# Output of a decoder layer: four VectorE operations into a contiguous tile, two stores of 2064-byte rows

### What does this kernel compute?

```python
def layer(x, ...):
    ...
    x = x + rms_norm(mixed, g_mix_post)
    f, conv_state = conv_ffn(rms_norm(x, g_ffn_pre), conv_prefix, w_up, conv_w, conv_b, w_down)
    x = x + rms_norm(f, g_ffn_post)        # y_prompt, y_sample: what the change assembles and stores
    return x, ...
```

### Which lines change?

A new tile `y_t` holds the result without halo columns. VectorE scales four tiles at once and adds them to the residual into `y_t`, twice; GpSimd has no part in it. Two stores of four tiles each read `y_t`, whose row in each partition is contiguous for four tiles (4 x 129 x 4 = 2064 bytes). The semaphore `y_first` goes.

```diff
+        y_t = sb("y_t", [P, KT, P + 1], F32, s_up)
...
-        NSTORE = KT // 2
+        NSTORE = KT // 4
...
-            for q in range(KT // 2):
-                if q < KT // 4:
-                    sp.wait_ge(y_first, q + 1)
-                else:
-                    sp.wait_ge(y_made, q - KT // 4 + 1)
-                sp.dma_start(y_out[:, 2 * q:2 * q + 2, :], two_tiles(trunk, q, OUT_COLS)).then_inc(stored, 16)
+            for q in range(NSTORE):
+                sp.wait_ge(y_made, q + 1)
+                sp.dma_start(y_out[:, 4 * q:4 * q + 4, :], y_t[:, 4 * q:4 * q + 4, :]).then_inc(stored, 16)
...
-            for q in range(KT // 4):
-                pool.wait_ge(scaled, KT // 2 + q + 1)
-                t = two_tiles(trunk, q, OUT_COLS)
-                G.tensor_tensor(t, t, two_tiles(sub, q, OUT_COLS), ALU.add).then_inc(y_first, 1)
...
-            def scale(n, q, cols):
-
-                t = two_tiles(sub, q, cols)
+            def scale(first, count, cols):
+
+                t = sub[:, first:first + count, cols]
                 V.tensor_tensor(t, t, rs_str[:, cols].unsqueeze(1).to_broadcast(t.shape), ALU.mult).then_inc(scaled, 1)
...
-                    scale(0, q, slice(0, NQ))
+                    scale(2 * q, 2, slice(0, NQ))
...
-            for q in range(KT // 2):
-                scale(1, q, OUT_COLS)
-            for q in range(KT // 4, KT // 2):
+            for q in range(NSTORE):
+                t = slice(4 * q, 4 * q + 4)
+                scale(4 * q, 4, OUT_COLS)
                 dve.wait_ge(scaled, KT // 2 + q + 1)
-                t = two_tiles(trunk, q, OUT_COLS)
-                V.tensor_tensor(t, t, two_tiles(sub, q, OUT_COLS), ALU.add).then_inc(y_made, 1)
+                V.tensor_tensor(y_t[:, t, :], trunk[:, t, OUT_COLS], sub[:, t, OUT_COLS], ALU.add).then_inc(y_made, 1)
```

More of the change, by code:

```diff
@@ L261, in build @@
          xlo_made, whi_made, wlo_made, sum_made, ss_key, k1_ps, kw_used, rt_part, rt_made, hsum_made, h_ready, state_in,
-         sphi_made, splo_made, lhi_made, llo_made, kv_stored, conv_stored, y_made, y_first) = (sem(n) for n in (
+         sphi_made, splo_made, lhi_made, llo_made, kv_stored, conv_stored, y_made) = (sem(n) for n in (
             "params_in", "k_first", "k_sum_made", "sel_made", "before_in", "before_ps", "before_made", "vsg_made", "pages_in", "v_sum_made", "k_raw", "sq_added", "stream_in", "id_in",
@@ L271, in build @@
             "sum_made", "ss_key", "k1_ps", "kw_used", "rt_part", "rt_made", "hsum_made", "h_ready", "state_in", "sphi_made",
-            "splo_made", "lhi_made", "llo_made", "kv_stored", "conv_stored", "y_made", "y_first"))
+            "splo_made", "lhi_made", "llo_made", "kv_stored", "conv_stored", "y_made"))
         NPARAM = 9
@@ L1176 @@
 OUT_COLS = slice(HALO, NQ)
-def two_tiles(t, q, cols):
-    return t[:, 2 * q:2 * q + 2, cols]
 def later_upto(i):
```

### What did one profiled run look like?

The page is one execution under the profiler, slowest core; times in us unless marked ns, Lnnn a source line. Parts: engine busy times, 40 slices in busy tenths (PEclk is TensorE's granted clock), DMA queues, the critical chain, the costliest instruction groups (busy, mean ns, idle before and its releaser), DMA issues.

```text
span 400.3 us, 6932 instructions; the slowest of 8 cores (397.0 to 400.3 us)
## 1 busy us (share of the span) xinstructions
PE 382.2 (95%) x2918; PEld 351.6 (88%) x2918; DVE 191.9 (48%) x420; ACT 114.4 (29%) x212; POOL 73.1 (18%) x115
## 2 busy tenths in 40 slices
PE   4899999999999999999999999999999999999980
PEld 4788878888699999899999999989999999999980
DVE  1696169920117557856676424240755565520002
ACT  3662120110214224344352440035432333230010
POOL 3321043000053213228723000013000000010001
PEclk9999999999999999999999999999999999999996
DMA  5999510290191409998895299995888886479505
GB/s 116 287 273 327 170 55 26 72 314 34 28 318 47 166 2 291 318 90 175 295 313 210 87 173 246 327 336 194 285 304 286 304 268 259 158 271 286 178 2 53
DMA packets 12414, 79.50 MB, mean 199 GB/s; under 512 B 2608, under 2 KB 4784, under 8 KB 7904
## 3 DMA queue, kind: packets, MB, share of 16 engines
q1 hardware_dynamic: 8432, 74.99, 61.2%
q10 hardware_dynamic: 3296, 2.31, 3.8%
q0 software_dynamic: 656, 1.76, 1.2%
HBM read 77.82 MB, written 1.24 MB: 197 GB/s over the span
## 4 chain that ended last, share of the span: by engine, by line
PE 94%; DMA 2%; DVE 1%; ACT 1%; issue 0%; POOL 0%; SPq 0%; DVEq 0%
PE ps L939 25%; PE ps L1144 20%; PE ps L879 12%; PE ps L923 11%; PE ps L1160 10%; PE ps L1126 4%; PE ps L1010 3%; PE ps L1035 2%; DMA ring<-w_in 2%; PE ps L1020 2%; PE ps L1025 2%; DVE sub L798 1%; PE ps L936 0%; PE ps L910 0%; PE ps L930 0%; PE ps L1075 0%
## 5 line engine op out<-in xcount | busy, mean ns | idle before, releaser
L1144 PE MATMUL ps<-h,ring 128*128 128x131 f32 x704 | 80.2, 275 | 0.3 <-ACT h L568 0.3
L1144 PEld LDWEIGHTS ps<-h,ring 128*128 128x128 f32 x704 | 79.8, 190 | 0.7 <-issue 0.5
L939 PE MATMUL ps<-h,ring 128*128 128x131 f32 (+2 forms) x640 | 79.8, 280 | 0.0
L939 PEld LDWEIGHTS ps<-h,ring 128*128 128x128 f32 x640 | 74.7, 189 | 4.7 <-issue 3.3
L1160 PE MATMUL ps<-g_t,ring 128*128 128x129 f32 x352 | 39.5, 274 | 0.0
L1160 PEld LDWEIGHTS ps<-g_t,ring 128*128 128x128 f32 x352 | 39.4, 191 | 0.0
L839 DVE SCALAR_TENSOR_TENSOR conv<-up_x,conv_p,conv 128x131 f32<-128x131 f32 x88 | 27.3, 352 | 13.9 <-ACT conv L580 13.2
L580 ACT ACTIVATE conv<-up_x,conv_p 128x131 f32<-128x131 f32 x44 | 19.5, 490 | 47.9 <-DVE up_x L829 47.9
L419 POOL TENSOR_SCALAR soft_hi<-soft 128x520 fp32r<-128x520 f32 x16 | 17.1, 1069 | 68.6 <-DVE soft L746 68.6
L523 ACT ACTIVATE soft<-zb 128x520 f32<-128x520 f32 x16 | 10.2, 639 | 61.7 <-DVE zb L709 61.7
L923 PE MATMUL ps<-w_lo,x_hi 128*128 128x512 f32 x64 | 25.3, 396 | 0.0
(11 more groups left out here) (177 smaller groups left out, 547.6 us busy)
## 6 DMA issues: line engine op xcount, KB each, us to landing
ring<-w_in SPq DMA_DIRECT2D x11, 2048.0 KB, 17.3
ring<-w_up SPq DMA_DIRECT2D x11, 2048.0 KB, 10.4
ring<-w_dn SPq DMA_DIRECT2D x8, 1408.0 KB, 7.6
ring<-w_br SPq DMA_DIRECT2D x3, 2048.0 KB, 11.9
x_raw<-x_keys SPq DMA_DIRECT2D x8, 513.0 KB, 9.9
ring<-w_out SPq DMA_DIRECT2D x2, 2048.0 KB, 12.4
ring<-w_in SPq DMA_DIRECT2D x8, 256.0 KB, 10.8
x_str<-x_keys ACTq DMA_DIRECT2D x1, 524.0 KB, 14.4
```

The lines of the kernel that those rows point to most:

```text
L939: t = M(out, w[:, k, ct * P:(ct + 1) * P], x[:, k, cols], start=(k == 0), stop=(k == count - 1))
L1144: t = M(tiles(UP_BANKS[n % 4], 2, NQ)[:, i, :], panel(p, KT)[:, k, (2 * (n % 2) + i) * P:(2 * (n % 2) + i + 1) * P], h2[:, k, :], start=(k ...
```

### What were the times without the change?

| what | value |
|---|---|
| median of 3 runs | 400.42 us (399.15 to 401.01) |
| the profiled execution, its own time | 402.09 us |
| its span, slowest core (core 3) | 400.3 us |
| spans of the eight cores | 397.0 to 400.3 us |
| mean granted TensorE clock of the cores | 0.980 to 0.990 |
| PE busy | 382.2 us (95%) |
| DVE busy | 191.9 us (48%) |
| ACT busy | 114.4 us (29%) |
| POOL busy | 73.1 us (18%) |
| HBM written | 1.24 MB |

### What was predicted before the run?

The prediction took the kernel as bound by TensorE almost to its end, with the change acting behind the last matmul. From 400.4 us it took 0.4 for VectorE and 2.4 for the stores: 397.6 us, range 395.4 to 400.2.

### Did it help?

Change in run time: -1.0%.

| | before | after |
|---|---|---|
| executions of the first comparison | 399.15 to 401.23 us | 395.60, 396.68, 396.84 us |
| ratio to before | 1 | 0.990 (0.9876 to 0.9923) |
| first multiply by `rs_str` to the end of the span | 10.2 us (core 3) | 5.3 us (core 3) |
| `y_out` data packets per core | 1,024 | 256 |
| issue to landing of a store, over the cores | 3.0 to 7.5 us | 2.0 to 2.3 us |

The kernel became faster by 1.0%, about 4.0 us (3.1 to 5.0). One of six executions before and three of six after, the profiled one among them, took 417 us or more, the latter with two or four cores of one die at a lower granted TensorE clock; such executions are left out here and in all that follows, and the rows of "after" are those of core 3, on the other die, whose span was 393.8 us.

What follows compares the result with a forecast made beforehand.

Steps and rivals of the forecast that it cites:

- Where the change acts: Behind the last matmul, where nothing else runs: every microsecond of scaling, adding and storing was said to be on the path.
- VectorE, 0.4 us to be gained: Scaling and adding behind the last matmul: four operations of 0.70 us, 2.8 us instead of 3.18, ending 0.4 us earlier.
- The tail: From the start of the last store's issue to the end: 4.5 us instead of 6.9, 2.4 us gained.
- the landing: Time from the last store's issue until it lands at the kernel's end, taken as 3.6 us.
- the closing part: Stretch between the last store's landing and the end of the span, taken as about 0.9 us.
- The allowance for stores twice as large and for eight cores writing at once: At the last stores: because of both, 3.6 us to land was taken, where the store of k_out landed in 2.9.
- The comparison for the landing: Store of k_out, 256 KB in pieces of 2,048 bytes, landed in 2.9 us; a last store like it gives 3.8 us tail.
- The reason given, fewer and larger pieces: At the final stores: 256 pieces of 2,064 bytes instead of 1,024 of 516 should land sooner, 2.4 us gained.
- The strongest way to the other side: At the last store: fixed delay and eight cores set landing, not piece count; landing at 7 us, 401.0 us in all.

### Why was the prediction right in its time, and only partly in its reason?

The change made the kernel 1.0% faster (ratio 0.990, 0.9876 to 0.9923), about 4.0 us; 397.6 us had been forecast, in a range of 395.4 to 400.2, and the executions took 395.6 to 396.8.

The main cause is in the stores to HBM. Before, they were 1,024 pieces of 516 bytes per core, and 960 of them began off every multiple of 64 bytes (counted from the start of the output tensor); such stores took up to 7.5 us to land. The change makes 256 pieces of 2,064 bytes, of which 192 begin off such a multiple, and its stores land in 2.0 to 2.3 us. Storing from the contiguous tile alone, with all else as before, gave a ratio of 0.9912; the four VectorE operations and two stores with the old pieces gave 1.0014.

- **Where the change acts.** The prediction said that everything behind the last matmul lies on the path. It does: on core 3 the stretch from the first multiply to the end fell by 4.9 us, from 10.2 to 5.3, and the kernel gained 4.0 us (3.1 to 5.0).
- **VectorE, 0.4 us to be gained.** 3.18 us became 2.77 us, with 0.70 us for each operation of 516 columns, as forecast. In the kernel's time it can't be seen: with the old pieces and two stores the ratio was 1.0014, and 8.0 us passed from the issue of the last store, twice as large, to the end; with four stores from the contiguous tile the ratio was 0.9912 with VectorE's old operations and 0.9907 with the new ones.
- **The tail, from the start of the last store's issue to the end, forecast to fall from 6.9 to 4.5 us.** This is the mis-sized term: it fell to 2.5 us on core 3. Of the 2.0 us between, 1.5 are the landing, 2.1 us where 3.6 had been taken, and 0.5 the closing part behind it, 0.4 us where 0.9 had been taken. The 0.9 came from setting the shortest landing of the four stores, 6.0 us, against the tail of the last one, which landed in 6.5. The allowance for stores twice as large and for eight cores writing at once wasn't needed. (In the profiled execution two of the eight cores stored some 20 us later than the rest; but with 1,024 pieces of 512 bytes on multiples of 64 bytes all eight landed within 2.6 us.)
- **The comparison for the landing, the store of another output, `k_out`.** It was 256 KB and landed in 2.9 us, and was said to be in pieces of 2,048 bytes. That reading was wrong: the trace has 64 packets of 4,096 bytes for it (80 packets less 16 small ones), read from rows of 512 bytes in the source. It was a fair sign that a store can land fast, but not of what makes it so. The traffic of that store, kernel before, core 3, from 64 to 69 us:

```profile
DMA packets 80, 0.26 MB, mean 52 GB/s; under 512 B 16, under 2 KB 16, under 8 KB 80
```

- **The reason given, fewer and larger pieces.** This step was right for this output and wrong as a rule. With 1,024 pieces of 512 bytes that begin and end on multiples of 64 bytes the gain was whole (0.9906 with rows 640 bytes apart; 396.0 and 397.3 us with rows 512 bytes apart), and with the same 1,024 pieces moved by 4 bytes it was gone (0.9993). That the change works because its pieces have fewer beginnings and ends off the grid, 384 instead of 1,920, is inferred from these runs; none moved its long pieces alone.
- **The strongest way to the other side**, that a fixed delay and the eight cores set the landing and not the number of pieces, with 401.0 us, was right that the number doesn't set it, and wrong in the outcome: the delay isn't fixed, but depends on the addresses. With the old pieces in two large stores its price was right, a landing of up to 7.7 us and 401.57 us.

The page "DMA: Bandwidth & Descriptors" of the Trainium skill, section "Specifications", gives 512 bytes as the smallest transfer for full rate, with a read-modify-write below it. In these runs the size didn't decide: pieces of exactly 512 bytes landed in 2.3 to 2.6 us when they began on a multiple of 64 bytes and in 3.3 to 7.9 us when they began 4 bytes behind one. The Trainium skill, page "DMA: Bandwidth & Descriptors", section "How a descriptor splits into AXI transactions", says that a transaction must start at a 256-byte boundary, so that a displaced read also fetches the unused bytes ahead of it. Counted as in its table, a 512-byte piece that begins 4 bytes behind such a boundary would take 17 beats instead of 16, an estimate from that page. Here the displaced side is the write. The direction agrees, but the measured cost is of another size, and where rows were 640 bytes apart every second piece began 128 bytes off a multiple of 256 without a cost that can be seen (2.3 to 2.6 us, against 2.3 to 2.5 with rows 512 bytes apart).

What stays open: how large the block is that a write should fill (4 bytes off was slow; 512 and 640 byte steps from the start of the tensor were fast, so 256 bytes is too large, and anything from 16 to 128 fits the order of the runs), whether the displaced beginning or the second incomplete end of a piece costs the time, why the loss isn't in proportion to the number of such ends, and how much the other cores add. A piece with an aligned beginning and an end 4 bytes over a multiple of 64 landed in 2.5 to 4.3 us, between the two. With displaced 512-byte pieces three of the eight cores landed within 4.5 us and two needed over 7.7; no run had one core alone write.

### What carries over to other kernels?

Look at the last store of a kernel as at any other stage: compare its issue-to-landing time with that of a clean store of the same size, since all of the difference is on the path. For a store to HBM in many short pieces look at where each piece begins and ends, ahead of how many there are: a row of 129 floats puts nearly every piece off the grid, and either remedy took most of the tail away, which was 6.9 us: contiguous runs over four rows left 2.5 us, rows padded to 640 bytes in HBM 3.3 us with all 516 bytes stored and 2.7 us with 512. When a layout change helps, vary number, size and place of the pieces apart before naming the cause.

### What did the runs show of the hardware?

- Writes to HBM in short pieces that begin and end off multiples of 64 bytes start fast and can then slow down: in the kernel before 287 GB/s in the first full slice of 0.36 us, then mostly 50 to 119 GB/s; with 512-byte pieces that begin and end on such multiples about 290 GB/s in each store to its end, and with 2,064-byte pieces about 400. The DMA packets can even be done 3.3 us ahead of the landing (stores in place from `trunk`, core 7).
- The issue of a store by the sync queue took 0.35 us with 2,064-byte pieces and 0.40 us with pieces of 516 bytes, at the same 258 KB: four times the pieces cost it next to nothing.
- In the kernel before, core 3, the first two multiplies of 258 columns took 0.43 and 0.42 us, and the two that began while GpSimd added tiles of the same tensors 0.96 and 0.95 us; earlier in the kernel, without GpSimd beside them, 262 columns took 0.43 us. The Trainium skill, page "SBUF — State Buffer", section "SBUF: two separate sides", says that a VectorE operation with two inputs in SBUF and a GpSimd operation that reads SBUF take a shared pair of ports as an exclusive lock for a whole instruction, and that the later one waits. The trace fits that: each of the two long multiplies ended 0.28 us after a sum of GpSimd did.
